# The 1/rms row made by TensorE products, the eighth block of V on its own, and x^T loaded first, in an encoder layer on eight cores

**Profile.** One profiled execution on the slowest core, in us unless ns is written; L12 is line 12 of the kernel. 1 busy time (PEld: TensorE's weight loads), 2 busy tenths in 40 slices (PEclk: granted clock), 3 DMA queues, 4 the chain that ended last, 5 costly groups with the idle time before them and its releaser, 6 DMA issues.

```text
span 507.3 us, 6213 instructions; the slowest of 8 cores (502.2 to 507.3 us)
## 1 busy us (share of the span) xinstructions
PE 415.3 (82%) x2410; PEld 361.7 (71%) x2410; DVE 319.3 (63%) x389; ACT 249.4 (49%) x352; POOL 95.8 (19%) x70
## 2 busy tenths in 40 slices
PE   0999500997799999999999999992777896999985
PEld 0888400986578888888889888882777675877863
DVE  2431578874656654444654346766586789999992
ACT  3441436662544623324423345666544595777831
POOL 1000000021101010010100100101110478269740
PEclk9999955898899999999999999997798998999997
DMA  7998930778424521201412114699979986799301
GB/s 227 329 183 141 258 102 1 193 233 202 124 60 157 137 83 49 84 11 61 152 48 84 24 68 155 202 303 321 377 261 288 284 286 221 249 329 338 120 0 41
DMA packets 25932, 86.06 MB, mean 170 GB/s; under 512 B 4880, under 2 KB 4880, under 8 KB 25904
## 3 DMA queue, kind: packets, MB, share of 16 engines
q1 hardware_dynamic: 22608, 81.57, 51.5%
q0 software_dynamic: 3152, 4.10, 3.9%
q10 hardware_dynamic: 144, 0.00, 0.0%
HBM read 85.02 MB, written 0.58 MB: 169 GB/s over the span
## 4 chain that ended last, share of the span: by engine, by line
PE 49%; DVE 24%; DMA 10%; ACT 7%; SPq 5%; issue 4%; POOL 1%; ACTq 0%; DVEq 0%; POOLq 0%
PE lin_ps L1088 18%; DMA w_raw<-in_weights 10%; PE lin_ps L1114 9%; PE lin_ps L1077 7%; DVE w_lo L793 6%; PE s_ps L1192 5%; ACT w_hi L670 4%; PE s_ps L1136 2%; DVE w_lo_map L793 2%; PE s_ps L1163 2%; DVE w_lo_gates L793 2%; SPq L581 2%; PE lin_ps L1176 1%; SPq L585 1%; PE tp_ps L1002 1%
## 5 line engine op out<-in xcount | busy, mean ns | idle before, releaser
L793 DVE TENSOR_TENSOR w_lo<-w_raw,w_hi 128x1024 fp32r<-128x1024 f32 x71 | 90.2, 1280 | 65.9 <-ACT w_hi L670 65.6
L670 ACT ACTIVATE w_hi<-w_raw 128x1024 fp32r<-128x1024 f32 x78 | 81.5, 1054 | 46.8 <-DMA w_raw<-in_weights 33.1
L1088 PE MATMUL lin_ps<-h_lo,w_hi 128*128 128x512 f32 x128 | 51.2, 400 | 0.0
L1088 PE MATMUL lin_ps<-h_hi,w_hi 128*128 128x512 f32 x128 | 50.1, 391 | 0.0
L1088 PE MATMUL lin_ps<-h_hi,w_lo 128*128 128x512 f32 x128 | 50.0, 390 | 0.0
L714 ACT ACTIVATE k_hi<-k_raw 128x512 fp32r<-128x512 f32 x16 | 10.1, 632 | 65.5 <-DVE k_raw L862 65.5
L1077 PE MATMUL lin_ps<-w_lo,h_hi 128*128 128x256 f32 x128 | 36.8, 287 | 0.0
L1077 PE MATMUL lin_ps<-w_hi,h_hi 128*128 128x256 f32 x128 | 36.2, 283 | 0.0
L1077 PE MATMUL lin_ps<-w_hi,h_lo 128*128 128x256 f32 x128 | 36.2, 283 | 0.0
L862 DVE TENSOR_TENSOR k_raw<-lin_ps,scale_bc 128x512 f32<-128x512 f32 x16 | 11.1, 692 | 32.6 <-PE lin_ps L1088 32.6
L1114 PE MATMUL lin_ps<-w_lo,h_hi 128*128 128x256 f32 x96 | 28.3, 295 | 2.8 <-DVE gate_a L902 2.8
(11 more groups left out here) (308 smaller groups left out, 1158.2 us busy)
## 6 DMA issues: line engine op xcount, KB each, us to landing
w_raw<-in_weights SPq DMA_DIRECT2D x92, 512.0 KB, 6.9
w_raw_map<-in_weights SPq DMA_DIRECT2D x12, 512.0 KB, 9.3
x_raw<-in_x_t SPq DMA_DIRECT2D x8, 512.0 KB, 11.1
x_tok<-in_x SPq DMA_DIRECT2D x8, 512.0 KB, 28.9
w_raw_end<-in_weights SPq DMA_DIRECT2D x8, 512.0 KB, 7.6
w_raw_own<-in_weights SPq DMA_DIRECT2D x8, 512.0 KB, 8.4
scale_bc<-in_weights SPq DMA_DIRECT2D x3, 512.0 KB, 9.5
probs<-in_weights SPq DMA_DIRECT2D x3, 512.0 KB, 10.0
```

What stands on the lines that cost most here:

```text
L670: act.activation(unit(u, 0), raw_unit(u), ACT.Copy).then_inc(w_hi_ready, 1)
L793: dve.tensor_tensor(unit(u, 1), raw_unit(u), f32(unit(u, 0)), ALU.subtract).then_inc(w_lo_ready, 1)
L1088: ins = pe.matmul(lin_bank(item), unit(units[0], w)[:, cols(k, P)], h_t[x][:, k, cols(half, HALF)], start=(k, w, x) == (0, 0, 1), stop=(k, ...
```

**Timings so far.**

- median of 3 runs: 510.89 us (510.05 to 511.24)
- the profiled execution: 509.1 us
- its span, slowest core (3): 507.3 us
- spans of the eight cores: 502.2 to 507.3 us
- PE busy: 415.3 us (82%)
- PEld busy: 361.7 us (71%)
- DVE busy: 319.3 us (63%)
- ACT busy: 249.4 us (49%)
- POOL busy: 95.8 us (19%)
- moved by DMA: 86.06 MB, mean 170 GB/s

**Reference program.**

```python
h = rms_norm(x, ln_mix_g)                 # x: 1024 tokens x 1024
proj = h @ w_in                           # q, k, v, pooling channels u, gate logits
o = diff_attention(q, k, v, rel_table, lam)           # 8 heads, two softmax maps each, chunk-causal
y_attn = rms_norm(o, subln_g) * (1 - lambda_init) @ w_proj_attn
y_pool = multiscale_pool(u, w_pool_grp, pool_scale) @ w_proj_pool    # causal window means 2, 4, 8, 16
x = x + (g_attn * y_attn + g_pool * y_pool) @ w_out
x = x + square(relu(rms_norm(x, ln_mlp_g) @ w_mlp_up)) @ w_mlp_down
return rms_norm(x, ln_final_g)
```

**Change tried.**

- The 1/rms row comes from products. VectorE writes a diagonal (the identity times `std`, spread over blocks) into `gate_a`, TensorE multiplies it with a matrix of ones, and VectorE copies the result out of PSUM into `scale_bc`. There are three pieces, blocks 0 and 1, 2 to 5, 6 and 7 (`ROWS`; steps `R.n` and `row.n`), in the `tp_ps` banks. The stores and loads by POOL go.
- For that one bank of V has to be free. The steps `VX.k` now cover token blocks 0 to 6 only. Block 7, `V.0.7`, has its 24 products in one piece, over all eight chunks, behind `R.1`, in the bank that block 0 has left. Units 0 to 3 are needed until then.
- The order of `START`: the VX steps stand between the h steps; `row.0` and `win` follow the last h; `norm.6`, `norm.7` and `rstd.1` follow `d.1`; `d.3` follows the eviction of the first seven blocks.
- The loads: x^T, the constants and units 0 to 3 and x blocks 0 and 1 first, then x blocks 2 to 7 together, then unit 4.
- `gates` becomes two steps that stand in the same place, and a wait of POOL names `ga` too.

```diff
 START = """
-    h.0 h.1 h.2 h.3 h.4 norm.0 norm.1 rstd.0 h.5 h.6 h.7 norm.2 norm.3 norm.4 win norm.5 d.0 norm.6 norm.7 rstd.1 d.1 d.2 d.3
-    VX.0 VX.1 VX.2 VX.3 VX.4 VX.5 VX.6 VX.7 V.0.0 V.0.1 V.0.2 V.0.3 V.0.4 V.0.5 V.0.6 V.0.7 lin.u.0 bias lin.u.1 lin.u.2 lin.u.3
+    h.0 VX.0 h.1 h.2 VX.1 h.3 h.4 VX.2 norm.0 norm.1 rstd.0 R.0 h.5 VX.3 h.6 VX.4 h.7 row.0 win VX.5 norm.2 norm.3 d.0 norm.4
+    VX.6 norm.5 d.1 norm.6 norm.7 rstd.1 d.2 VX.7 R.1 V.0.0 V.0.1 V.0.2 V.0.3 V.0.4 V.0.5 V.0.6 row.1 d.3 V.0.7 R.2 lin.u.0 row.2
+    bias lin.u.1 lin.u.2 lin.u.3 tp.z.0 K.0.0 tp.z.1 lin.q.0 K.0.1 lin.map.0 lin.map.1 lin.q.1 lin.map.2 lin.map.3 tp.q.0 lambda
...
-CHUNK_AHEAD = (0, 1, 1, 2, 2, 3, 3, 4)
-PACK_AHEAD = 3
-X_AHEAD = (2, 2, 4, 4, 5, 5, 6, 6)
-
-EARLY = steps("h.0 h.1 h.3 h.5 h.6 h.7")
+CHUNK_AHEAD = (0, 1, 1, 2, 2, 3, 3, 3)
+PACK_AHEAD = 1
+X_AHEAD = (1, 1, 4, 4, 4, 4, 4, 4)
+
+EARLY = steps("h.0 h.2 h.4 h.6 rstd.1 rstd.1")
...
-VX_BANKS = (0, 1, "t0", "t1", "s0", "s1", "s2", "s3")
+VX_BANKS = (0, 1, "t0", "s0", "s1", "s2", "s3")
+VX_LAST = ("V", 0, TB - 1)
+ROWS = ((0, 2), (2, 6), (6, 8))
...
-            for n, (a, b) in enumerate(X_PARTS):
-                pool.wait_ge(x_inv, n + 1)
-                pool.dma_start(std_rows[a:b].rearrange("t p -> p t"), std[:, a:b], allow_slow_non_contiguous=True).then_inc(std_stored, 16)
-                pool.wait_ge(std_stored, 16 * n + 16)
...
+                    dve.wait_ge(x_inv, n + 1)
+                    dve.tensor_tensor(diag[:, a:b], ident.rearrange("p (a n) -> p a n", a=1).to_broadcast([P, b - a, P]),
+                                      std[:, a:b].rearrange("p (t a) -> p t a", a=1).to_broadcast([P, b - a, P]), ALU.mult)\
+                        .then_inc(diag_ready, 1)
+                if kind == "row":
+                    n = item[1]
+                    a, b = ROWS[n]
+                    dve.wait_ge(row_full, n + 1)
+                    dve.tensor_copy(scale_bc[:, a * P:b * P], row_ps(n)).then_inc(row_copied, 1)
...
-                    for t in range(TB):
+                    for t in range(TB - 1):
...
+                elif item == VX_LAST:
+                    wait_bank(item)
+                    for k in range(KC):
+                        for x, w in PASSES:
+                            ins = pe.matmul(lin_bank(item), h_t[x][:, k, cols(TB - 1, P)], unit(units[k // 2], w)[:, cols(k % 2, HALF)],
+                                            start=(k, x, w) == (0, 0, 1), stop=(k, x) == (KC - 1, 1))
+                        if k % 2 and k < KC - 1:
+                            ins.then_inc(unit_done, 1)
+                    ins.then_inc(lin_full, 1)
+                elif kind == "R":
+                    n = item[1]
+                    pe.wait_ge(diag_ready, 1 if n == 0 else 2)
+                    if n == 0:
+                        pe.wait_ge(ones_set, 1)
+                    elif n == 1:
+                        pe.wait_ge(row_copied, 1)
+                    else:
+                        wait_freed(pe, ("V", 0, 2))
+                    a, b = ROWS[n]
+                    pe.matmul(row_ps(n), ones[:, :], diag[:, a:b], start=True, stop=True).then_inc(row_full, 1)
...
-                    wait_freed(pe, ("V", 0, TB - 1))
+                    wait_freed(pe, ("V", 0, TB - 2))
```

More of the change, by code:

```diff
@@ L105 @@
     S.5 exp.5.1 K.6.0 exp.5.0 V.3.4 diff.5 K.6.1 PT.5 V.3.5 AV.5 V.3.6 V.3.7 lin.ga.1
-    S.6 exp.6.1 K.7.0 lin.ga.2 exp.6.0 lin.ga.3 diff.6 K.7.1 PT.6 gates lin.pp.0 AV.6 o_norm.0.4 lin.pp.1
+    S.6 exp.6.1 K.7.0 lin.ga.2 exp.6.0 lin.ga.3 diff.6 K.7.1 PT.6 gates.gp gates.ga lin.pp.0 AV.6 o_norm.0.4 lin.pp.1
     S.7 exp.7.1 lin.pp.2 exp.7.0 tp.o.0 lin.pp.3 diff.7 PT.7 o_norm.4.7 pre.lin.pa.0 AV.7 pre.lin.pa.1
@@ L155, in units_for @@
         return UNITS[("VX", item[1] // 2 * 2)]
+    if item == VX_LAST:
+        return [u for k in range(0, KC, 2) for u in UNITS[("VX", k)]]
     if item[0] in ("V", "K"):
@@ L206, in number @@
         kind = item[1] if item[0] == "lin" else item[0]
-        if item[:2] == ("V", 0):
+        if item[:2] == ("V", 0) and item != VX_LAST:
             BANK[item] = (VX_BANKS[item[2]], None)
@@ L228, in number @@
         elif kind == "VX":
-            new, ends = 1 - item[1] % 2, item[1] % 2 == 1
+            new, ends = 1 - item[1] % 2, False
         elif item[:2] == ("V", 0):
-            new, ends = 0, False
+            new, ends = 0, item == VX_LAST
         elif kind == "V":
@@ L248, in number @@
             last = last and not ahead
-            if item == ("VX", KC - 1):
-                DONE[u] = ("lin_full", TB)
-            elif kind in ("down", "VX") or not last:
+            if kind == "down" or not last:
                 mids += 1
@@ L588, in _ @@
                 for k in range(KC):
+                    if k == 2 and u == PACK_AHEAD:
+                        sp.dma_start(pack[:, :], consts).then_inc(pack_in, 16)
                     if CHUNK_AHEAD[k] == u:
@@ L643, in _ @@
                 load_near(h)
[L646 removed]
+            pool.wait_ge(lin_full, 1 + max(LIN[i] for i in LIN if i[0] in ("K", "V") or i[1] == "ga"))
             pool.dma_start(x_own[:, :], x_blocks[0]).then_inc(late_in, 16)
@@ L754, in _ @@
                 elif kind == "gates":
-                    for w, gate in (("gp", gate_p), ("ga", gate_a)):
-                        wait_freed(act, ("lin", w, NG - 1))
-                        act.activation(gate[:, :], gate[:, :], ACT.Sigmoid, scale=std[:, 0:1]).then_inc(gate_on, 1)
+                    w = item[1]
+                    gate = {"gp": gate_p, "ga": gate_a}[w]
+                    wait_freed(act, ("lin", w, NG - 1))
+                    act.activation(gate[:, :], gate[:, :], ACT.Sigmoid, scale=std[:, 0:1]).then_inc(gate_on, 1)
                 elif kind == "out":
```

33 lines of the change are left out of this document (15 added, 18 removed).

**Forecast.** VectorE's row was taken to set the time after 57.9 us, its windows waiting until 58.00; `lin.u.1` starting 22.9 us earlier, less 0.8 for late units, gave 22.1, from 510.9 to 488.8 us, range 485.0 to 497.5.

**Outcome.** Run time went down by 4.2%.

The changed kernel took 490.99 us (median of four executions, 486.68 to 491.88), the kernel before 511.06 beside it; the ratio is 0.958 (95% interval 0.951 to 0.965). Forecast were 488.8 us, 485.0 to 497.5. The profiled execution took 491.62 us. Two later measurements of the same kernel gave medians of 504.2 and 504.9 us, outside that range, beside 512.9 and 517.9 for the kernel before. With them goes the granted clock, which in some executions is lower for the two cores of a pair (0 and 1, 2 and 3, and so on). I therefore compare mechanisms on **undisturbed cores**, whose pair is within 0.015 of the kernel's best mean clock (where one number is given for them it is their median), and count the disturbed pairs apart.

The account below looks back on a forecast made before the run.

Parts of the forecast that it names:

- The stall goes with the stores: Loads from 33 to 47 us: their collapse ends once the small-piece stores are removed; forecast case without stall 0.64.
- the rule of packets: Skill's rule that DMA engines alternate queues by packet, so 16 small pieces per engine cost loads next to nothing.
- The loads: Start of the kernel: the new queue lands unit 3 at 29.9 us and x^T chunk 7 at 28.4.
- the windows: VectorE's pooling steps, needing all h and the row's first piece; to start at 34.1 instead of 58.00 us.
- From the windows to T: VectorE's and TensorE's rows from 34.1 us through V evictions, eighth block and bias product, to 71.3.
- T: Point where the products of `lin.u.1` begin; forecast 71.3 instead of 94.24 us, 22.9 earlier.
- Behind T: After `lin.u.1` begins: almost the same program order, with 0.8 us lost, between 0 and 5.
- the late units: Weight units 9 to 16, loaded only from 61.5 us on; expected to cost 0.8 us.
- From T on the shift passes to the end: Later steps wait only on this program's slots, banks and engines, so the shift reaches the end: sum 22.1 us.
- B: Rival, chance 0.18: the load stall stays and hits the x blocks, VectorE loses 4.5 us; 493.3 us, up to 495.
- C: Rival, chance 0.12: units behind the eighth block load at 200 GB/s, `lin.q.1` 5 us late; 493.0 us.
- D: Rival, chance 0.03: load collapse returns at 61.5 us with units 9 to 12, slower than before; some 515 us.

Follow-up runs that it names:

- e1: Changed kernel with the transposed store of 256 4-byte pieces to HBM put back, read by nobody: median 505.7 us, undisturbed cores 0 and 1 486.0 and 489.4.
- e7: Changed kernel with a store of 256 4-byte pieces, each 512 bytes from the next: three executions 503.3 to 505.2 us, time not compared.
- e5: Changed kernel run again unaltered on a second chip: 504.2 us against 512.9 for the kernel before, ratio 0.982.
- e3: Changed kernel with the order of the loads as in the kernel before: median 503.9 us, undisturbed cores 0 and 1 479.0 and 483.4.
- e4: Kernel before with only the new order of the loads: median 525.2 us against 513.6, undisturbed cores 508.9 against 504.7.
- e10: Changed kernel with 25 unread products filling TensorE's idle time ahead of the eighth block: median 489.85 us, undisturbed cores 481.7.
- e11: Changed kernel with VectorE's gaps filled and 8 unread products in TensorE's last gap: 485.95 us, ratio to the kernel before 0.944.

**Why the prediction was right, and where not.**

*The stall goes with the stores.* Right, by e1 and e7. Not to follow the conclusion from the rule of packets was right for these pieces, which share a stretch; for pieces that lie apart (e7) it would have been wrong.

*The loads.* Unit 3 was to land at 29.9; ScalarE got it at 32.13, after a wait of 0.18. The old queue had moved 283 GB/s up to 27.1, the new one 274, and chunk 4 had kept ScalarE waiting 2.33. So the windows started at 36.12, not 34.1. Between the eight cores of that execution they start at 31.7 to 36.1; core 3 was the last. In e5 the same core has 31.97. The term was worked on one core and is 4 us apart between these two executions.

*From the windows to T.* The lengths held: windows to first eviction 25.0 us (forecast 25.2, from 34.1 to the end of `d.2` at 59.3). Of the row products that of 512 columns is recorded with 1.02 (forecast 1.0); behind R.2, of 256 columns, the next product starts after 0.24 (forecast 0.5, bounds 0.12 and 1.94). R.0 waited 1.1 us, not 0.2, under cover. The eighth block took 7.5, not 7.0, with the clock at 0.50 for 3 us as the earlier trace rows had it. T is 73.55 against 71.3: 2.0 of the 2.25 us are the windows'.

*Behind T.* **This step had the wrong sign.** I took 0.8 us of loss for the late units. ScalarE's wait for such a unit was there and as small as forecast:

```profile
83.51 1.06 ACT L673 ACTIVATE w_hi<-w_raw 128x1024 fp32r<-128x1024 f32 x1 [0.63 <-DMA w_raw<-in_weights]
```

10.0 us behind T (forecast 9.7, before 9.2). Yet T to the end fell from 413.1 to 411.5 us. The 36 us behind T, before (94 to 130) and after (73 to 109):

```profile
94.00:130.00 36.00, 32.13 (x205) 29.21 (x204) 22.71 (x29) 18.18 (x24) 5.93 (x11) 0.95 0.79 219
```
```profile
73.00:109.00 36.00, 30.95 (x206) 27.73 (x204) 26.91 (x35) 21.75 (x28) 5.96 (x12) 1.00 0.82 249
```

As many products in 1.2 us less of busy time, at 1.00 instead of 0.95. Set product by product against T, the two runs keep step up to T + 28.4, and by T + 31.8 the kernel before is 1.5 us behind. These are the same dense products, behind a wait of 2.8 us for `gate_a`, before and after:

```profile
122.60:126.00 3.40, 3.40 (x17) 3.40 (x18) 1.24 (x2) 0.69 (x1) 0.00 (x0) 0.50 0.52 186
```
```profile
101.90:105.30 3.40, 3.40 (x29) 3.40 (x30) 1.91 (x3) 1.46 (x3) 0.65 (x1) 1.00 0.38 115
```

The kernel before had a fall to half clock there, the changed one none; it has its own from 110.4 to 113.8 us, which costs it next to nothing against the kernel before. I had not counted such falls; what decides on which wait one follows, these traces do not show. So on core 3 the errors (+2.25, -0.8, -1.6) nearly cancel, and its gain of 22.3 us is the forecast 22.1 by luck as much as by working.

*From the core to the median.* "From T on the shift passes to the end" is the step that failed. It took the clock behind T as given. In the first measurement three of four executions had pairs in the mild form, and the one without took 486.68 us, 4.3 less than the median. That the median came within 2.2 us of the forecast is thus owed to a chip and executions without deep pairs. On the later chips the cores of deep pairs took 493.5 to 504.6 us, 10 to 22 more than undisturbed ones, and the forecast's range did not hold.

*Rivals.* B's mechanism is real (e1: 6 to 7 us where I had 4.5) but needs the store. C did not come: the wait was 0.63. D did not either: 62 to 70 us had 107 GB/s with little queued, 70 to 80 had 288. None of the rivals was the clock.

**What to carry to other kernels.**

A tiny transposed store to memory can bring the loads of a pair of cores nearly to a stop for 12 to 14 us: look for it wherever the load rate collapses, and make the row on chip, or spread its pieces. Before moving loads forward, read which of them the next engine's row really waits for: the same order gave nothing (e3) or lost 4 us (e4). When a long wait shrinks to a few us ahead of dense products, look at the granted clock of all cores over several executions, and try to fill the rest of it, even with products that nobody reads (e10, e11, on one chip).
